# A fourth place for weights in the first four pairs of each layer, and the pooling mixer's loads issued by GpSimd as the fifth pair begins

## The chip, the cores and the metric

The kernel runs on one core of one Trainium2 chip. A core has five engines that run their own instruction streams and meet at semaphores: TensorE (PE, matrix products), VectorE (DVE), ScalarE (ACT), GpSimd (POOL) and SyncE (SP), which here only issues transfers. Transfers are carried by 16 DMA engines, which every issuing engine shares. The metric is the time of the whole program on the device in microseconds; the program before takes 1523.58 us (median of 3 runs, 1522.99 to 1528.08).

## The reference

Two transformer layers over 520 tokens of width 1024 (512 of a prompt, 8 of a sample), all in float32. Layer 0 mixes tokens with dilated attention and a gated linear recurrence, layer 1 with a causal mean pool. Behind each mixer stands a hierarchical mixture of experts, and that is what the change is about:

```
h = rmsnorm(x, norm_ffn[layer])
x = x + hier_moe(h, ...)                  # top 1 of 4 groups, then top 2 of its 8 experts: 32 experts a layer
expert_block: jnp.dot(jax.nn.silu(jnp.dot(xb, w1[eb])) * jnp.dot(xb, w3[eb]), w2[eb])
pool_mixer:   mixed = win_sum / cnt - hf   # windows 2, 4, 8, 16 in four channel groups of 256
              outs.append(jnp.einsum('btc,cd->btd', mixed, w_groups[gi]));  concat(outs) * scale
```

Each expert has w1 and w3 (1024 x 512) and w2 (512 x 1024), 2 MB each in float32. With 520 tokens and two experts for each, nearly every expert has some rows, and all 64 experts' weights (403 MB) are read once.

## The kernel before

All memory on the chip is handled by hand: one tensor `arena` (28,000 and some words in each partition, `at(lo, ...)` is a view at word `lo`) and one tensor `ring` of six slots of `PIECE` = 4096 words in each partition. In the mixture the experts are taken two at a time: 16 pairs a layer (`PAIRS`), each with three *pieces*, w1, w3 and w2 of both experts, 4 MB each. A piece fills two neighbouring slots of `ring`, one for each expert, so `ring` has three *places*: w1 always goes to the first, w3 to the second, w2 to the third.

SyncE issues the pieces (`load`, line 677). The first three of a layer go as soon as their slots are free of what was there before; each later one waits for the piece that stood in the same place one pair earlier: w1 for `w1_used`, w3 for `h_done`, w2 for `y_done`. TensorE adds 1 to each of these at the end of the products that read the piece.

In a pair (`pair`, from line 2271) TensorE multiplies 64 gathered token rows of each expert by w1 and w3 (line 2125, 32 products of 128x512 for each), turns the token rows of the next pair (`turn`, line 2268, 8 transposes), turns the gated product (line 2285), and multiplies by w2 (line 2135, 32 products). VectorE and ScalarE copy and gate between these steps. GpSimd gathers the token rows (line 769, from the table `hn_rows` in device memory) and scatters the results (line 775, to `y_rows`). In its loop round i it first waits until the rows of pair i+1 are turned and gathers those of pair i+2, then waits for the results of pair i and scatters them. All that GpSimd issues goes through one queue (q0 in the profile), all that SyncE issues through q1, all that ScalarE issues through q10.

Ahead of the first pair of a layer stand the last router steps, the stores of the normed rows to `hn_rows` (GpSimd, line 784, one for each of five tiles of tokens) and the first gather.

Layer 1's mixer needs constants and weights of its own (called *the mixer's loads* below): a table `c_pool` (128 rows of 6.4 KB), `state_pool` (120 rows of 4 KB), `pool_scale` and `norm_mix` (each spread to 128 partitions, 4 KB), and four `pool_w` of 256 rows of 1 KB. ScalarE issues these eight transfers (lines 1117 to 1122) in layer 0 when the output projection is done, just before the mixture. Seven of them land in words 0 to 2048 and 22216 to 26888 of `arena`, one in `gain[0]`. VectorE multiplies `pool_w` by the scale (line 1702) after the first pair of layer 0.

## Time and profile before

| what | value |
|---|---|
| time, median of 3 runs | 1523.58 us (1522.99 to 1528.08) |
| the profiled execution, whole | 1524.23 us |
| its span | 1522.4 us |
| mixture of layer 0, first pair's products to last results | 436.1 to 921.7 us |
| mixture of layer 1, first pair's products | from 1012.4 us |
| moved by DMA | 493.46 MB, 324 GB/s over the span |
| DMA rate inside a mixture | 424 and 425 GB/s |
| TensorE busy | 83% of the span |

The span is the time from the first to the last instruction that the profiler recorded; what is left of the execution's time, 1.8 us, lies around it. The profile cuts the span into 40 slices of 38 us: from slice 13 to 24 (layer 0) and again from 29 to 38 (layer 1) the 16 DMA engines are busy all the time. How one reads it: where DMA is full and TensorE is not, the transfers set the pace, and a change is worth what it does to the bytes of that stretch or to the moment at which it starts.

### The profile page before, as it was taken

The page shows a single profiled execution, that of the slowest core. Times are in us where ns is not written, and L with a number is a line of the kernel's source. Part 1 is how long each engine was busy: PE and PEld are TensorE (multiplying, and loading weights), DVE is VectorE, ACT ScalarE, POOL GpSimd, SP SyncE. Part 2 cuts the span into 40 slices and gives each one's busy share as a digit, 9 for nine tenths or more (in the row PEclk, how much of TensorE's full clock was granted, in tenths as well). Part 3 has the DMA queues.
Part 4 walks back from the last instruction along what each step waited for, and adds up shares of the span by engine and source line. Part 5 has one row for each costly group of instructions (what it writes and reads, how often), then busy time and mean ns, then how long its engine had stood idle before and what let it go on. Part 6 is the DMA issues. An engine that isn't in the chain of part 4 may idle for free.

```text
span 1522.4 us, 14447 instructions
## 1 busy us (share of the span) xinstructions
PE 1264.8 (83%) x5792; PEld 617.7 (41%) x5792; DVE 358.6 (24%) x807; ACT 249.3 (16%) x442; POOL 81.1 (5%) x94
## 2 busy tenths in 40 slices
PE   6989899999878787787888689978878777887885
PEld 3679776644533232222322236743223222232221
DVE  2064487421431001000100007341000100010006
ACT  3243553332200000000000003310000000000002
POOL 1000000000001000000000000000000000000000
PEclk9999999999969999999999999769989999999998
DMA  9344656426269999999999999129999999999994
GB/s 349 87 101 140 211 154 211 114 77 249 110 234 429 427 427 427 428 427 427 426 424 427 428 413 372 70 102 423 428 427 428 428 427 428 427 426 424 427 415 167
DMA packets 74782, 493.46 MB, mean 324 GB/s; under 512 B 16827, under 2 KB 22619, under 8 KB 49645
## 3 DMA queue, kind: packets, MB, share of 16 engines
q1 hardware_dynamic: 57152, 449.35, 71.9%
q0 software_dynamic: 12928, 34.18, 6.9%
q10 hardware_dynamic: 4661, 9.38, 1.8%
q8 instruction: 26, 0.43, 0.1%
q14 instruction: 15, 0.12, 0.0%
HBM read 480.80 MB, written 36.56 MB: 340 GB/s over the span
## 4 chain that ended last, share of the span: by engine, by line
PE 47%; DMA 44%; DVE 4%; issue 2%; ACT 2%; ACTq 0%; SPq 0%; DVEq 0%; POOLq 0%
DMA ring<-in_moe_w 41%; PE ps L2125 19%; PE ps L1799 5%; PE ps L1806 5%; PE ps L2058 3%; PE ps L2135 3%; PE ps L2115 1%; DMA ring<-in_w_in 1%; PE ps L1848 1%; PE ps L2163 1%; PE ps L2096 1%; PE ps L2310 1%; DMA hn_rows<-arena 1%; PE ps L1829 1%; DVE arena L1292 1%
## 5 line engine op out<-in xcount | busy, mean ns | idle before, releaser
L2125 PE MATMUL ps<-ring,arena 128*64 128x512 f32 x2048 | 494.4, 640 | 149.2 <-DMA ring<-in_moe_w 146.5
L2125 PEld LDWEIGHTS ps<-ring,arena 128*64 128x64 f32 x2048 | 152.1, 147 | 487.5 <-issue 291.1
L2135 PE MATMUL ps<-ring,arena 128*64 128x512 f32 x1024 | 229.9, 601 | 26.7 <-issue 16.6
L1673 DVE TENSOR_TENSOR arena<-arena,ps 128x512 f32<-128x512 f32 x32 | 22.0, 688 | 815.4 <-ACT arena L1128 815.4
L2135 PEld LDWEIGHTS ps<-ring,arena 128*64 128x64 f32 x1024 | 85.4, 138 | 149.2 <-issue 139.2
L1799 PE MATMUL ps<-arena,ring 128*128 128x260 f32 x512 | 119.2, 392 | 0.9 <-ACT arena L852 0.9
L1128 ACT ACTIVATE arena<-ps 128x512 f32<-128x512 f32 x32 | 19.1, 597 | 571.6 <-PE ps L2125 571.6
L1799 PEld LDWEIGHTS ps<-arena,ring 128*128 128x128 f32 x512 | 98.5, 196 | 18.1 <-issue 1.7
L1134 ACT ACTIVATE arena<-ps,arena 128x1024 f32<-128x1024 f32 x32 | 35.6, 1114 | 313.3 <-PE ps L2135 313.3
L1806 PE MATMUL ps<-ring,arena 128*128 128x512 f32 x192 | 86.1, 594 | 0.9 <-DMA ring<-in_w_in 0.9
L769 POOL DMA_INDIRECT arena<-hn_rows,arena x32 | 32.3, 1011 | 561.9 <-PE ps L2268 544.6
L2058 PE MATMUL ps<-ring,arena 128*128 128x512 f32 x128 | 58.3, 610 | 0.0
L1806 PEld LDWEIGHTS ps<-ring,arena 128*128 128x128 f32 x192 | 35.3, 190 | 38.6 <-issue 36.8
L775 POOL DMA_INDIRECT y_rows<-arena x30 | 31.7, 1056 | 328.6 <-ACT arena L1134 328.6
L2268 PEld LDWEIGHTS ps<-arena 128*128 128x128 f32 x256 | 31.9, 193 | 27.5 <-issue 24.3
L2268 PE MATMUL ps<-arena 128*128 128x128 f32 x256 | 38.5, 296 | 3.0 <-DMA arena<-hn_rows,arena 3.0
L1685 DVE TENSOR_TENSOR arena<-ps,arena 128x1024 f32<-128x1024 f32 x32 | 38.9, 1215 | 6.5 <-PE ps L2268 6.5
L2285 PE MATMUL ps<-arena 128*128 128x128 f32 x128 | 23.9, 309 | 17.0 <-DVE arena L1673 17.0
L2058 PEld LDWEIGHTS ps<-ring,arena 128*128 128x128 f32 x128 | 24.3, 195 | 27.9 <-issue 27.9
L835 ACT ACTIVATE arena<-arena 128x1024 f32<-128x1024 f32 (+1 forms) x25 | 26.3, 1051 | 43.3 <-DVE arena L1530 24.3
L1678 DVE COPY arena<-ps 128x512 f32<-128x512 f32 x32 | 22.1, 692 | 26.9 <-PE ps L2285 26.9
L2285 PEld LDWEIGHTS ps<-arena 128*128 128x128 f32 x128 | 17.8, 208 | 24.5 <-DVE arena L1673 24.5
(288 smaller groups left out, 942.6 us busy)
## 6 DMA issues: line engine op xcount, KB each, us to landing
ring<-in_moe_w SPq DMA_DIRECT2D x96, 4096.0 KB, 22.8
ring<-in_w_in SPq DMA_DIRECT2D x7, 2048.0 KB, 20.3
y_rows<-c_zero POOLq DMA_DIRECT2D x2, 4160.0 KB, 18.1
ring<-y_rows SPq DMA_DIRECT2D x8, 1024.0 KB, 14.2
arena<-in_x_prompt SPq DMA_DIRECT2D x8, 512.0 KB, 5.8
ring<-in_w_out SPq DMA_DIRECT2D x2, 2048.0 KB, 12.6
hn_rows<-arena POOLq DMA_DIRECT2D x8, 512.0 KB, 3.3
arena<-i_rows SPq DMA_DIRECT2D x8, 256.0 KB, 7.3
```

The lines of the kernel that those rows point to most:

```text
L769: pool.indirect_dma_start(out=to, out_offset=None, in_=hn_rows[l][:, :], in_offset=bass.IndirectOffsetOnAxis(ap=slots, axis=0), bounds_che ...
L775: pool.indirect_dma_start(out=rows[:, :], out_offset=bass.IndirectOffsetOnAxis(ap=slots, axis=0), in_=of, in_offset=None, bounds_check=2 * ...
L835: link(nc.scalar.activation(junk_[0:n], x_, ACT.Square, accum_out=r_))
L1134: nc.scalar.activation(yst, ps[:, 5:7, :].rearrange("p a b -> p (a b)"), ACT.Copy, scale=scale).then_inc(y_out, 1)
L1685: V.tensor_tensor(xgT, ps[:, 0:2, :].rearrange("p a (k c) -> p (a k) c", k=4), wide(gain_of_rows[:, l, :], [P, KC, 2 * CAP], 2), ALU.mult) ...
L1799: last = T.matmul(ps[:, piece % 2, 0:HALF], w1v[:, slot, k, m * P:(m + 1) * P], hT[:, k, part * HALF:(part + 1) * HALF], start=(k == 0), s ...
L1806: last = T.matmul(ps[:, piece % 2, :], hT[:, k, m * P:(m + 1) * P], w1v[:, slot, k, :], start=(k == 0), stop=(k == KC - 1))
L2058: last = T.matmul(ps[:, b + c, :], catT[:, k, t * P:(t + 1) * P], w1v[:, WOUT_SLOT + c, k, :], start=(k == 0), stop=(k == KC - 1))
L2125: last = T.matmul(ps[r_, 2 + j, :], xgT[:, k, r_], w1v[:, slot, k, :], start=(k == 0), stop=(k == KC - 1))
L2135: last = T.matmul(ps[r_, 5 + c, :], hactT[:, k, r_], w2v[:, piece_slot(half, 2), k, c * 512:(c + 1) * 512], start=(k == 0), stop=(k == FC ...
L2268: last = T.transpose(ps[:, k // 4, (k % 4) * P:(k % 4 + 1) * P], xg[:, k:D:KC], ident)
L2285: t_ = T.transpose(ps[:, 4, k * P:(k + 1) * P], hact[:, k:FE:FC], ident)
```

## The change

Four things are changed.

1. The arena gives a fourth place, `fourth`: words 0 to 4096 for one expert's weights and 22216 to 26312 for the other's. It is used by pieces 3, 7 and 11 of a layer, counted from 0: in the first four pairs (`TURNS`) piece n = 3i + j goes to place n mod 4, and from the fifth pair on to place j as before. A piece in the fourth place is issued as two transfers of 2 MB.
2. So that the places change, the first loads of a layer are written out: piece 3 (w1 of the second pair) is issued right behind the first three, in layer 1 once the mixer's last product is done (`pool_done`); pieces 4 to 14 wait for the piece four before them; from piece 15 on each waits for the one three before it, as before. On TensorE four pairs are written out instead of one, then the loop.
3. The mixer's loads have to leave the fourth place free, so they are issued by GpSimd in its round i = 3 of layer 0, behind the scatter of the fourth pair's results and a wait for `y_done` of four pairs.
4. VectorE's multiplication of `pool_w` by the scale moves from before its loop to the middle of it (before round 8). A small table of the router, `ecmp`, moves within the arena.

```diff
-        ecmp = at(2048, NOV, NE)
+        ecmp = at(26900, NOV, NE)
+        fourth = [at(lo, PIECE) for lo in (0, 22216)]
+        TURNS = 4
...
+        def slot_at(i, j):
+            return (3 * i + j) % 4 if i < TURNS else j
+
+        def weights(slot, half):
+            return fourth[half] if slot == 3 else ring[:, 2 * slot + half, :]
+
+        def landed(l, i, j, turned):
+            if turned and slot_at(i, j) == 3:
+                return 32 * (3 * l + (3 * i + j) // 4 + 1)
+            if turned:
+                return 16 * ((PAIRS - 1) * l + (3 * i + j) // 4 + 1)
+            return 16 * ((PAIRS - 1) * l + i)
...
-            def load(l, i, j, before):
+            def load(l, i, j, slot, before):
                 if before is not None:
-                    sp.wait_ge((w1_used, h_done, y_done)[j], before)
+                    sp.wait_ge((w1_used, h_done, y_done)[before[0]], before[1])
+                rows = pair_rows(("moe_w1", "moe_w3", "moe_w2")[j], l, i)
+                if slot == 3:
+                    for half in range(2):
+                        sp.dma_start(fourth[half], rows[:, half, :]).then_inc(wt_in[slot], 16)
+                else:
+                    sp.dma_start(ring[:, 2 * slot:2 * slot + 2, :], rows).then_inc(wt_in[slot], 16)
...
-                with sp.Fori(1, PAIRS) as i:
+                if l == 1:
+                    sp.wait_ge(pool_done, TILES)
+                load(l, 1, 0, 3, None)
+                for n in range(4, 3 * (TURNS + 1)):
+                    i, j = n // 3, n % 3
+                    load(l, i, j, slot_at(i, j), ((n - 4) % 3, PAIRS * l + (n - 4) // 3 + 1))
+                with sp.Fori(TURNS + 1, PAIRS) as i:
                     for j in range(3):
-                        load(l, i, j, PAIRS * l + i)
+                        load(l, i, j, j, (j, PAIRS * l + i))
...
                     if i + 1 < PAIRS:
                         pool.wait_ge(y_out, PAIRS * l + i + 1)
                         scatter(y_rows[l], yst, yslot[:, i:i + 1], y_stored)
+                    if l == 0 and i == TURNS - 1:
+                        pool.wait_ge(y_done, TURNS)
+                        pool.wait_ge(state_stored, 16 * HEADS)
+                        pool.dma_start(at(22216, 1536 + 64), consts["c_pool"]).then_inc(pool_in, 16)
...
+                        for g in range(NG):
+                            pool.dma_start(poolw[:, g], a["pool_w"][0, g].rearrange("(k p) c -> p k c", p=P)).then_inc(pool_in, 16)
...
-                if l == 0:
-                    act.wait_ge(wo_done, 2 * TILES + 1)
-                    act.wait_ge(state_stored, 16 * HEADS)
-                    act.dma_start(at(22216, 1536 + 64), consts["c_pool"]).then_inc(pool_in, 16)
...
+                with dve.Fori(1, PAIRS // 2) as i:
+                    gated(i, False)
+                    columns(i + 1, False)
                 if l == 0:
                     dve.wait_ge(pool_in, 16 * (4 + NG))
                     link(V.tensor_tensor(poolw, poolw, wide(pscale...), ALU.mult))
-                with dve.Fori(1, PAIRS - 1) as i:
+                with dve.Fori(PAIRS // 2, PAIRS - 1) as i:
...
                 turn(0, True)
-                pair(0, True, False)
-                turn_members(range(NT))
-                with pe.Fori(1, PAIRS - 1) as i:
-                    pair(i, False, False)
+                base = (0, 1, 2)
+                for i in range(TURNS):
+                    pair(i, i == 0, False, [slot_at(i, j) for j in range(3)], True)
+                    if i == 0:
+                        turn_members(range(NT))
+                with pe.Fori(TURNS, PAIRS - 1) as i:
+                    pair(i, False, False, base, False)
```

What SyncE has in a row at the start of layer 0's mixture, before the change (the three rows with 128x2x4096 are one piece each; the loop over the other 15 pairs begins at the branch):

```order
L669 DMA arena<-in_x_sample 8x1024
L677 DMA ring<-in_moe_w1 128x2x4096
L677 DMA ring<-in_moe_w3 128x2x4096
L677 DMA ring<-in_moe_w2 128x2x4096
L704 UNCONDITIONAL_BRANCH
```

and with it (each row with arena and x2 is a piece in the fourth place, as two transfers):

```order
L693 DMA ring<-in_moe_w1 128x2x4096
L693 DMA ring<-in_moe_w3 128x2x4096
L693 DMA ring<-in_moe_w2 128x2x4096
L691 DMA arena<-in_moe_w1 128x4096 x2
L693 DMA ring<-in_moe_w3 128x2x4096
L693 DMA ring<-in_moe_w2 128x2x4096
L693 DMA ring<-in_moe_w1 128x2x4096
L691 DMA arena<-in_moe_w3 128x4096 x2
```

The pieces keep their sequence w1, w3, w2; the fourth stands directly behind the third and, in layer 0, has no wait of its own.

What GpSimd has in a row in layer 0 from the gather of the fifth pair's token rows on, before the change (rows with hn_rows are gathers, rows with y_rows scatters of results):

```order
L769 DMA arena<-hn_rows,arena 128x1024
L775 DMA y_rows<-arena 1040x1024
L769 DMA arena<-hn_rows,arena 128x1024
L775 DMA y_rows<-arena 1040x1024
L769 DMA arena<-hn_rows,arena 128x1024
```

and with it:

```order
L791 DMA arena<-hn_rows,arena 128x1024
L797 DMA y_rows<-arena 1040x1024
L791 DMA arena<-hn_rows,arena 128x1024
L797 DMA y_rows<-arena 1040x1024
L827 DMA arena<-c_pool 128x1600
L828 DMA arena<-in_state_pool 120x1024
L829 DMA arena<-in_pool_scale 128x1024
L830 DMA arena<-in_norm_mix 128x1024
L832 DMA arena<-in_pool_w 128x2x256 x4
L791 DMA arena<-hn_rows,arena 128x1024
```

The eight transfers left ScalarE and now stand between the scatter of the fourth pair and the gather of the seventh pair's token rows.

## Rows read from the trace of the kernel before

**Rows 1.** The page: span; TensorE's busy time and share; DMA by 40 slices, in tenths.
```profile
span 1522.4 us, 14447 instructions
...
PE 1264.8 (83%) x5792; PEld 617.7 (41%) x5792; DVE 358.6 (24%) x807; ACT 249.3 (16%) x442; POOL 81.1 (5%) x94
...
DMA  9344656426269999999999999129999999999994
```

**Rows 2.** The page: the chain that ended last, shares of the span by line.
```profile
DMA ring<-in_moe_w 41%; PE ps L2125 19%; PE ps L1799 5%; PE ps L1806 5%; PE ps L2058 3%; PE ps L2135 3%; PE ps L2115 1%; DMA ring<-in_w_in 1%; PE ps L1848 1%; PE ps L2163 1%; PE ps L2096 1%; PE ps L2310 1%; DMA hn_rows<-arena 1%; PE ps L1829 1%; DVE arena L1292 1%
```

**Rows 3.** Stretches: stretch and length; busy us (instructions) by engine; clock, DMA share, GB/s.
```profile
446.00:906.00 460.00, 364.82 (x1635) 134.10 (x1633) 40.72 (x48) 26.95 (x31) 30.66 (x29) 0.96 1.00 425
...
1021.00:1490.00 469.00, 376.64 (x1663) 137.64 (x1657) 39.52 (x49) 27.54 (x32) 29.17 (x29) 0.95 1.00 424
```

**Rows 4.** Timeline of SyncE from 430 us: start, duration, instructions merged.
```profile
446.36 18.55 SPq L677 DMA_DIRECT2D ring<-in_moe_w  x3
```

**Rows 5.** Timeline of TensorE, layer 0: start, duration, line; idle before and its releaser.
```profile
436.06 16.95 PE L2125 MATMUL ps<-ring,arena 128*64 128x512 f32 x64 [1.32 <-DVE arena L1685]
...
594.19 7.09 PE L2125 MATMUL ps<-ring,arena 128*64 128x512 f32 x32 [3.70 <-DMA ring<-in_moe_w]
601.21 1.15 PE L2268 MATMUL ps<-arena 128*128 128x128 f32 x8
...
604.28 7.09 PE L2135 MATMUL ps<-ring,arena 128*64 128x512 f32 x32 [0.83 <-DMA ring<-in_moe_w]
615.06 8.78 PE L2125 MATMUL ps<-ring,arena 128*64 128x512 f32 x32 [3.70 <-DMA ring<-in_moe_w]
625.46 7.09 PE L2125 MATMUL ps<-ring,arena 128*64 128x512 f32 x32 [1.61 <-DMA ring<-in_moe_w]
```

**Rows 6.** DMA issues 446 to 906 us, then 446 to 447.5: KB each, us to landing.
```profile
ring<-in_moe_w SPq DMA_DIRECT2D x45, 4096.0 KB, 23.1
...
arena<-hn_rows,arena POOLq DMA_INDIRECT x14, 11.2
...
ring<-in_moe_w SPq DMA_DIRECT2D x1, 4096.0 KB, 12.2
```

**Rows 7.** Timeline of SyncE up to 420 us: its first three pieces, merged.
```profile
352.45 56.44 SPq L677 DMA_DIRECT2D ring<-in_moe_w  x3
```

**Rows 8.** The chain in order of time, ahead of layer 0's first pair: start, us, what.
```profile
414.41 10.41 DMA hn_rows<-arena
...
425.68 7.04 DMA arena<-hn_rows,arena
```

**Rows 9.** Timeline of TensorE, the start of layer 1's mixture.
```profile
982.00 5.01 PE L2115 MATMUL ps<-arena 128*8 128x256 f32 x16
...
1012.35 15.54 PE L2125 MATMUL ps<-ring,arena 128*64 128x512 f32 x64 [1.32 <-DVE arena L1685]
```

**Rows 10.** Timeline of GpSimd there: the last store and the first gather.
```profile
997.14 0.54 POOL L784 DMA_DIRECT2D hn_rows<-arena  x1 [3.31 <-ACT arena L1064]
1004.23 1.08 POOL L769 DMA_INDIRECT arena<-hn_rows,arena  x1 [6.54 <-DVE arena L1642]
```

**Rows 11.** DMA issues in 1004 to 1010 us: KB each, us to landing.
```profile
arena<-hn_rows,arena POOLq DMA_INDIRECT x1, 4.1
```

**Rows 12.** DMA queue of ScalarE in 412 to 432 us: packets, MB, share.
```profile
q10 hardware_dynamic: 1608, 3.37, 47.4%
```

**Rows 13.** DMA queues in 365 to 375 us: packets, MB, share of 16 engines.
```profile
q1 hardware_dynamic: 206, 3.38, 82.7%
q0 software_dynamic: 175, 0.65, 16.1%
```

**Rows 14.** DMA queue of GpSimd in 194 to 200 us, one transfer of 128x512.
```profile
q0 software_dynamic: 80, 0.26, 13.9%
```

**Rows 15.** Timeline of GpSimd from 535 us, pairs 3 and 4 counted from 0.
```profile
551.62 1.01 POOL L775 DMA_INDIRECT y_rows<-arena  x1 [9.35 <-ACT arena L1134]
571.90 1.01 POOL L769 DMA_INDIRECT arena<-hn_rows,arena  x1 [19.27 <-PE ps L2268]
```

More of the change, by code:

```diff
@@ L456, in build @@
         y_final = sem("y_final")
-        wt_in = [sem(f"wt_in{j}") for j in range(3)]
+        wt_in = [sem(f"wt_in{j}") for j in range(4)]
         w1_used = sem("w1_used")
@@ L2117, in maps, with products, results @@
                 last.then_inc(pool_done, 1)
-            def products(j, slots):
+            def products(j, pieces):
+                mats = [w.rearrange("p (k f) -> p k f", k=KC) for w in pieces]
                 for k in range(KC):
-                    for half, slot in enumerate(slots):
+                    for half, w in enumerate(mats):
                         r_ = slice(half * CAP, (half + 1) * CAP)
-                        last = T.matmul(ps[r_, 2 + j, :], xgT[:, k, r_], w1v[:, slot, k, :],
+                        last = T.matmul(ps[r_, 2 + j, :], xgT[:, k, r_], w[:, k, :],
                                         start=(k == 0), stop=(k == KC - 1))
                 return last
-            def results(halves):
+            def results(pieces):
+                mats = [w.rearrange("p (k d) -> p k d", k=FC) for w in pieces]
                 for c in range(2):
                     for k in range(FC):
-                        for half in halves:
+                        for half, w in enumerate(mats):
                             r_ = slice(half * CAP, (half + 1) * CAP)
-                            last = T.matmul(ps[r_, 5 + c, :], hactT[:, k, r_], w2v[:, piece_slot(half, 2), k, c * 512:(c + 1) * 512],
+                            last = T.matmul(ps[r_, 5 + c, :], hactT[:, k, r_], w[:, k, c * 512:(c + 1) * 512],
                                             start=(k == 0), stop=(k == FC - 1))
@@ L2269, in turn, with pair @@
                     last.then_inc(x_turned, 1)
-                def pair(i, first, last):
+                def pair(i, first, last, slots, turned):
                     pe.wait_ge(xT_ready, PAIRS * l + i + 1)
@@ L2276, in pair @@
                     for j in range(2):
-                        pe.wait_ge(wt_in[j], 16 * PAIRS * l + 16 * i + 16)
-                        products(j, (piece_slot(0, j), piece_slot(1, j))).then_inc((w1_used, h_done)[j], 1)
+                        pe.wait_ge(wt_in[slots[j]], landed(l, i, j, turned))
+                        products(j, [weights(slots[j], half) for half in range(2)]).then_inc((w1_used, h_done)[j], 1)
                     if not last:
@@ L2286, in pair @@
                     t_.then_inc(hact_turned, 1)
-                    pe.wait_ge(wt_in[2], 16 * PAIRS * l + 16 * i + 16)
+                    pe.wait_ge(wt_in[slots[2]], landed(l, i, 2, turned))
                     pe.wait_ge(hactT_ready, PAIRS * l + i + 1)
@@ L2291, in pair @@
                         pe.wait_ge(y_out, PAIRS * l + i)
-                    results((0, 1)).then_inc(y_done, 1)
+                    results([weights(slots[2], half) for half in range(2)]).then_inc(y_done, 1)
                 def turn_members(tiles):
@@ L2321, in experts @@
                 n_over = pe.value_load(tables[l][0:1, NOV:NOV + 1], min_val=0, max_val=NOV)
-                pair(PAIRS - 1, False, True)
+                pair(PAIRS - 1, False, True, base, False)
                 with pe.If(n_over > 0):
@@ L2338, in experts @@
                             pe.wait_ge(over_step[l], over_count(j, COLUMNS))
-                            products(0, OVER_SLOT[0:1])
-                            products(1, OVER_SLOT[1:2]).then_inc(over_step[l], 1)
+                            products(0, [ring[:, OVER_SLOT[0], :]])
+                            products(1, [ring[:, OVER_SLOT[1], :]]).then_inc(over_step[l], 1)
                             pe.wait_ge(over_step[l], over_count(j, GATED))
@@ L2346, in experts @@
                             pe.wait_ge(over_step[l], over_count(j, ACT_COLUMNS))
-                            results((0,)).then_inc(over_step[l], 1)
+                            results([ring[:, OVER_SLOT[2], :]]).then_inc(over_step[l], 1)
                             pe.wait_ge(over_step[l], over_count(j, OUT))
```

15 lines of the change are left out of this document (4 added, 11 removed).

## The prediction, written before the change was run

> **What bounds the kernel now.** I read the page first. TensorE is busy for 83% of the span, and DMA stands at nine tenths or more in slices 13 to 24 and 29 to 38 [rows 1]; the chain that ended last is for 41% a wait for pieces of experts' weights [rows 2]. The table of stretches then says how full: from 446 to 906 us and from 1021 to 1490 us the 16 DMA engines are busy all the time at 425 and 424 GB/s, while TensorE works 365 of 460 and 377 of 469 us [rows 3]. Both mixtures are bound by the bytes that pass. So each layer's mixture lasts as long as this: the moment at which the unbroken stream begins, and the bytes in it.
>
> The stream begins when TensorE has read the first w1, not when the mixture's first pieces are there: SyncE's first issue of it stands at 446.36 us [rows 4], 10.3 us behind the first product at 436.06 [rows 5]. Until then three pieces have been loaded and the weights' queue has no place to fill. Once it runs, a piece lands 23.1 us after its issue, against 12.2 for the first, which finds an empty queue [rows 6]: a piece waits about 11 us behind an older one. That reserve is what may be lost without harm.
>
> **A fourth place, both layers.** Piece 3 can now be loaded before TensorE starts, so 44 pieces and not 45 are left for the stream. 4096 KB are 4.19 MB, at 425 GB/s 9.9 us in each layer, if the stream still begins with the first w1 read and has no gap. In the first four pairs a piece waits for the one four before it, which asks for nothing later than now. At the hand-over piece 15 waits for piece 12; TensorE needs 7.1 us for a piece's products [rows 5] and DMA 9.9 to bring one, so TensorE is waiting by then, and piece 12 has been read long before piece 14 has landed. I cost the hand-over at nothing; its cover is the 11 us above.
>
> **Layer 0's start.** Piece 3 is issued right behind piece 2, at about 409 us (352.45 + 56.44, [rows 7]), so q1 has 8.4 MB, some 20 us of work, and the mixer's loads are no longer beside it. The last store to hn_rows (issued at 414.4) took 10.41 us and the first gather 7.04 [rows 8]; gathers in the stream take 11.2 [rows 6]. The gather now runs beside q1 nearly to its end (8.4 MB, two stores and itself, about 432 us), where the mixer's loads on ScalarE's queue ended at about the same time before. I take +1.5 us, between -0.6 (the store is faster with one rival queue fewer) and +4 (the gather takes the stream's 11.2).
>
> **Layer 1's start.** Piece 3 goes at the mixer's last product, which ends at 987.0 us [rows 9], and is some 10 us of work beside the last stores, until about 1001. The last store is issued at 997.1 and the gather at 1004.2, which had waited for VectorE and not for the store [rows 10]; it takes 4.1 us there [rows 11] and is not slowed any more, since q1 is empty. Two 512 KB stores stand ahead of the last one: 16 rows for each DMA engine, each after one weight row of 16 KB, so all is done at about 1002 to 1003.5, just in time. I take +0.4 us, from 0 to +4.
>
> **The mixer's loads, bytes.** They ran ahead of the stream and cost nothing but contention there; now they are in it. In 412 to 432 us they were 3.37 MB and 47.4% of 16 engines for 20 us [rows 12], that is 9.5 us; by their bytes at 425 GB/s it is 7.9. I take 8.7. It is what DMA loses whoever issues them. That ScalarE no longer issues them ahead of the gate exponential is worth nothing: the first pair waits for the store and the gather.
>
> **The mixer's loads, their place in the queue.** This is the uncertain term. GpSimd's queue is served in order, and behind these loads stands the gather of the seventh pair's rows. TensorE needs it in the sixth pair, at 601.2 us [rows 5]. How does q0 get on beside the weights? In 365 to 375 us q1 moved 206 packets and q0 175, q1's of 16 KB and q0's of 4 KB [rows 13]: turn by turn, one packet each. A weight packet takes 0.61 us at a sixteenth of 425 GB/s. So the number of packets decides, not the bytes. The first four loads have 32 rows for each DMA engine, the eight completions are 8, and pool_w has 64 rows of 1 KB. GpSimd's transfer of 128 rows of 2 KB was 80 packets [rows 14], that is 64 for the data and 16 completions, so two rows went as one packet of 4 KB. If pool_w is packed to 4 KB too, it is 16 packets and the sum 56; by two rows 72; by single rows, as on ScalarE's queue, 104. With 0.61 us for each turn and 9.5 for their own time: 44, 53 or 73 us.
>
> The scatter ahead of them was issued at 551.6 [rows 15], now some 10 - 1.5 us earlier; the loads begin at about 545 and end at 589, 598 or 618. The gather then needs its own 7 us: rows are there at 596, 605 or 625. By then the mixer's bytes have given back the advance, so TensorE asks at about 601 as before. In the first case nothing waits. In the second TensorE stalls 4 us, but SyncE has two pieces issued, those which TensorE took at 615.1 and 625.5 [rows 5], so q1 is busy to 623, and the results of the sixth pair (3.1 us after the rows, 7.1 long) are done at 615: no loss. I take nothing for this term, from 0 to +12 (below).
>
> The Trainium skill bears on just this count: DMA: Bandwidth & Descriptors, section "SWDGE vs HWDGE vs iDMA", says that GpSimd's descriptors are grouped into packets of preferably no more than 4096 bytes and that an engine changes queues only between packets. By that the first count would hold; for rows of 2 KB the trace agrees (80 packets), for 1 KB no row shows it.
>
> **The sum.** Layer 0: +1.5 - 9.9 + 8.7 = +0.3. Layer 1: -9.9 + 0.4 = -9.5. Together -9.2 on the profiled execution's 1524.23 us (span 1522.4 and 1.8 around it): 1515.0. The median stands 0.65 lower, so 1514.4 us. In the likeliest case the ends are: layer 0 -0.6 - 9.9 + 7.9 = -2.6 to +4 - 9.9 + 9.5 = +3.6, layer 1 -9.9 to -7; not all ends together, 1510.5 to 1519.
>
> VectorE's product with pool_w in the middle of its loop costs nothing: its engine works 41 of 460 us [rows 3]. The written-out pairs on TensorE add no work.
>
> **Rivals.** First, slower: the loads clog GpSimd's queue. pool_w goes row by row, 104 turns, and rows for the seventh pair land at 625. q1 has run dry at 623, and since w2 of the sixth pair is read only at 635, its queue stands still to about 637, less 2 us of q0's own traffic: 12 us lost. The time is 1514.4 + 12 = 1526.5, and if TensorE comes back from its 24 us of waiting at the lower clock, as at the start of pair 0 (16.95 us for 64 products against 7.09 for 32 [rows 5]) or worse at half speed for its results (+7), 1533. It decides once the loads need more than about 60 us; q1's two pieces in reserve end it from above. For it: ScalarE's queue had 1608 packets [rows 12]. Against: [rows 14]. Chance 0.13, half of it above 1528.2.
>
> Second: piece 3 delays layer 1's start. If the last stores land late and the gather goes out 4 us later, 1518.4. For it: the 10.41 us of the store in layer 0, which had weights beside it; against: 7 us between the last store and the gather. 0.07.
>
> Third: the advance is given back at the hand-over, because TensorE with two or three pieces still unread keeps a place too long; then layer 1 gains nothing and layer 0 pays the mixer's bytes: 1534. Against it, TensorE works 24 us in a pair of 31 (365 and 460 us for 15 pairs, [rows 3]). 0.03.
>
> Fourth: the mixer's loads are cheaper than their bytes, in gaps that the stream's 425 GB/s do not show: 1508. 0.02.
>
> **Chances.** The forecast 0.75. A difference of 0.3% (4.6 us, so 1519.0 and 1528.2) is about what can be told from none. Faster by more: the forecast, a little less than all, 0.74, half of the second, the fourth: 0.79. Slower by more: half of the first and the third: 0.09. Within: 0.12. The range reaches from 1510.5 to 1522, which leaves the first and third rival out.
>
> **What would show it.** In the stretches of both layers DMA at 424 to 427 GB/s without a break, and the time from the first products to the last results 9 to 10 us shorter than now in layer 1, but about equal in layer 0. The issue of piece 3 at about 409 and 987 us. q0 in 545 to 590 us with some 890 packets and 3.4 MB; pool_w's packets near 4 KB. The gather of the seventh pair's rows landing before 602. The prediction is wrong if q1 shows a gap near 620 to 640, if TensorE stalls long on that gather, if the first gather of layer 1 waits for a store and not for VectorE, or if the first product of layer 0 stands later than 440.

## The result and the profile after

In the same session the kernel before took 1527.1 us (median of 12 runs, 1522.99 to 1531.48) and the changed kernel 1523.05 us (median of 12, 1517.35 to 1525.34). The ratio is 0.9966 [0.9954, 0.9979]: 5.2 us less, between 3.2 and 7.0. The three runs shown ahead of the prediction had a median of 1523.58, 3.5 us under that of all 12, so the ratio tells more than the distance to the forecast. Faster it is, by 5.2 us and not by the 9.2 of the sum, and the median stands 1 us above the stated range. (Counted from 1527.1, the same range would have ended at 1525.5, and the median would lie inside it.)

The page of the changed kernel: span; busy shares; TensorE's granted clock and the DMA share in 40 slices; queues; the chain that ended last.

```profile
span 1521.0 us, 14369 instructions
...
PE 1271.0 (84%) x5792; PEld 623.2 (41%) x5792; DVE 358.3 (24%) x807; ACT 249.4 (16%) x442; POOL 85.1 (6%) x102
...
PEclk9999999999969998999999999769999999999998
DMA  9344656426269999999999998349999999999993
...
q1 hardware_dynamic: 57248, 449.35, 72.2%
q0 software_dynamic: 13824, 37.59, 7.4%
...
DMA ring<-in_moe_w 38%; PE ps L2151 20%; PE ps L1824 6%; PE ps L1831 5%; PE ps L2162 4%; PE ps L2083 3%; PE ps L2140 1%; DMA hn_rows<-arena 1%; DMA ring<-in_w_in 1%; PE ps L1873 1%; DMA arena<-hn_rows,arena 1%; PE ps L2190 1%; PE ps L2121 1%; PE ps L2337 1%; PE ps L1854 1%
```

The share of the wait for pieces went from 41 to 38% [rows 2], and a gather ahead of the mixtures (arena<-hn_rows,arena) came into the chain. The two spans differ by only 1.4 us; they began differently, though: SyncE's first piece was issued at 352.45 us before [rows 7] and at 354.48 after, in work that the change does not touch (over all profiles of this case it lies between 350.5 and 357.6). So I compare stages, each counted from the end of the one before:

| us | before | after | after, again | forecast |
|---|---|---|---|---|
| first piece issued, to layer 0's first product | 83.61 | 84.58 | 84.78 | +1.5 |
| to layer 0's last matmuls (20 of 128x512) | 486.99 | 489.35 | 489.34 | -1.2 |
| to layer 1's first product | 89.30 | 90.78 | 90.27 | +0.4 |
| to the start of the last instruction | 506.56 | 498.33 | 498.67 | -9.9 |

("After, again" is a second set of runs of the same kernel, shown last among the experiments.) The changed kernel won 8.2 us in the last stage and lost 4.8 in the three before it. Layer 0's start lost 1.0 us where 1.5 were expected. The chain of the changed kernel there, in order of time (start, us, what), answers to [rows 8]:

```profile
416.44 10.53 DMA hn_rows<-arena
...
427.84 7.89 DMA arena<-hn_rows,arena
```

The store takes 10.53 us as against 10.41, the gather 7.89 as against 7.04. At the start of layer 1 the chain runs through the store, which it did not before [rows 10]. GpSimd's timeline there, changed kernel (start, duration, line; idle time ahead and what ended it):

```profile
995.81 0.53 POOL L806 DMA_DIRECT2D hn_rows<-arena  x1 [16.36 <-ACT arena L1096]
998.97 0.53 POOL L806 DMA_DIRECT2D hn_rows<-arena  x1 [2.62 <-ACT arena L1096]
1002.53 0.54 POOL L806 DMA_DIRECT2D hn_rows<-arena  x1 [3.03 <-ACT arena L1096]
1011.28 1.09 POOL L791 DMA_INDIRECT arena<-hn_rows,arena  x1 [8.22 <-DMA hn_rows<-arena]
```

The last store's landing, before and then changed kernel (KB, us from issue to landing):

```profile
hn_rows<-arena POOLq DMA_DIRECT2D x1, 32.0 KB, 2.1
hn_rows<-arena POOLq DMA_DIRECT2D x1, 32.0 KB, 7.9
```

The last store landed 7.9 us after its issue; before it landed in 2.1. The gather's releaser is now hn_rows<-arena, 8.75 us behind the store's issue instead of 7.09 [rows 10].

### The profile page after: what moved, and what is told of

It is laid out like the page before. It is cut to its first block, busy times and chain, and to the rows that moved or that the text cites. A ratio compares the mean times of both kernels' runs of the same rounds, so it can differ in the third digit from the quotient of the medians.

```text
span 1521.0 us, 14369 instructions
## 1 busy us (share of the span) xinstructions
PE 1271.0 (84%) x5792; PEld 623.2 (41%) x5792; DVE 358.3 (24%) x807; ACT 249.4 (16%) x442; POOL 85.1 (6%) x102
## 4 chain that ended last, share of the span: by engine, by line
PE 50%; DMA 41%; DVE 4%; issue 2%; ACT 2%; SPq 0%; ACTq 0%; DVEq 0%; POOLq 0%
DMA ring<-in_moe_w 38%; PE ps L2151 20%; PE ps L1824 6%; PE ps L1831 5%; PE ps L2162 4%; PE ps L2083 3%; PE ps L2140 1%; DMA hn_rows<-arena 1%; DMA ring<-in_w_in 1%; PE ps L1873 1%; DMA arena<-hn_rows,arena 1%; PE ps L2190 1%; PE ps L2121 1%; PE ps L2337 1%; PE ps L1854 1%
## 5 line engine op out<-in xcount | busy, mean ns | idle before, releaser
L2151 PE MATMUL ps<-ring,arena 128*64 128x512 f32 x1920 | 471.9, 649 | 136.0 <-DMA ring<-in_moe_w 133.3
L2151 PEld LDWEIGHTS ps<-ring,arena 128*64 128x64 f32 x1920 | 146.6, 149 | 457.4 <-issue 281.4
L2162 PE MATMUL ps<-ring,arena 128*64 128x512 f32 x960 | 215.6, 601 | 27.9 <-issue 17.4
L2162 PEld LDWEIGHTS ps<-ring,arena 128*64 128x64 f32 x960 | 79.5, 138 | 143.3 <-issue 133.4
L1831 PE MATMUL ps<-ring,arena 128*128 128x512 f32 x192 | 86.1, 594 | 1.1 <-DMA ring<-in_w_in 1.1
L2295 PEld LDWEIGHTS ps<-arena 128*128 128x128 f32 x256 | 32.0, 193 | 32.0 <-issue 23.5
L2151 PE MATMUL ps<-arena 128*64 128x512 f32 x128 | 28.3, 594 | 0.0
```

Source lines behind the costliest of these rows:

```text
L1831: last = T.matmul(ps[:, piece % 2, :], hT[:, k, m * P:(m + 1) * P], w1v[:, slot, k, :], start=(k == 0), stop=(k == KC - 1))
L2151: last = T.matmul(ps[r_, 2 + j, :], xgT[:, k, r_], w[:, k, :], start=(k == 0), stop=(k == KC - 1))
L2162: last = T.matmul(ps[r_, 5 + c, :], hactT[:, k, r_], w[:, k, c * 512:(c + 1) * 512], start=(k == 0), stop=(k == FC - 1))
L2295: last = T.transpose(ps[:, k // 4, (k % 4) * P:(k % 4 + 1) * P], xg[:, k:D:KC], ident)
```

## Experiments

Each edit is against the changed kernel unless said otherwise. Ratios are to the kernel before, whose median was 1528.0, 1527.4 or 1528.0 us in the three sessions.

**One layer at a time.** A list says in which layers the fourth place is used; with layer 1 alone the mixer's loads also go back to ScalarE, ahead of the gate exponential.

```diff
+        FOUR = (1,)
...
-                load(l, 1, 0, 3, None)
+                if l in FOUR:
...
+                    load(l, 1, 0, 3, None)
...
-                    if l == 0 and i == TURNS - 1:
...
-                        pool.dma_start(at(22216, 1536 + 64), consts["c_pool"]).then_inc(pool_in, 16)
...
+                    act.wait_ge(wo_done, 2 * TILES + 1)
...
+                    act.dma_start(at(22216, 1536 + 64), consts["c_pool"]).then_inc(pool_in, 16)
```

> The fourth place in layer 1 alone; layer 0 and the mixer's loads (on ScalarE, ahead of the mixture) as in the kernel before. Theory A, from the two profiles: the stream of layer 1 is shorter by 9.0 us from its first issue to the last results, but starts 1.4 to 2.2 us later because the last store to hn_rows has weights beside it: about -7 us against before (ratio 0.9954). Theory B, the forecast's own terms: -9.5 us (0.9938). Theory C, that the difference between the two profiles is mostly run-to-run: anything from -4 to -10 without its start being later. In the profile A wants the last store to land some 8 us after its issue and not 2, and the first gather to be released by it.

Measured: 0.9934 [0.9913, 0.9955], 1517.71 us. The last stage is 496.9 us, layer 0 as before (83.8 and 487.0), layer 1's start 2.2 us longer (91.5). The signs of theory A are there: the first gather waits for the last store, which landed 7.1 us after its issue. The gain of 10.1 us, between 6.9 and 13.3, holds both theories; the stages of the one profiled execution give 7.3.

The other half has `FOUR = (0,)` and leaves the loads on GpSimd's queue.

> The fourth place in layer 0 alone, with the mixer's loads on GpSimd in round 3; layer 1 with three places. Theory A: the mixer's loads cost about 12 us in the stream and not 8.7, the start is 1 us later, the place gives 9 to 9.9 back: +2.5 to +3.5 us against before (ratio 1.0016 to 1.0023). Theory B, the forecast: +0.3 us (1.0002). Both say that it does not pay in layer 0; A wants under 427 GB/s in the stretch in which both queues have work.

Measured: 1.0015 [0.9998, 1.0031], 1529.16 us; the last stage is 506.8, layer 0's 488.7. So the gain is all layer 1's. Layer 0's half costs 2.3 us, between -0.3 and +4.7, where the sum had +0.3. Layer 1's start, which this edit leaves as it was before, took 86.1 us and not 89.3: TensorE's granted clock was 0.83 in 30 us of the mixer (963 to 993 us), where the kernel before had 0.72 (955 to 985). So the stage between the layers can differ by 3 us between executions for that reason alone.

**The first gather ahead of piece 3.** SyncE waits for the first pair's rows before it issues the piece, in both layers.

```diff
+                if l in (0, 1):
+                    sp.wait_ge(xg_in, 16 * PAIRS * l + 16)
                 load(l, 1, 0, 3, None)
```

> The changed kernel, but SyncE issues the fourth piece only when the first gather of the layer has landed, so that the stores and the gather have the DMA engines for themselves. Theory A: both layers' first products come 1 to 2 us earlier (last store in layer 1 about 2 us instead of 8), and the fourth piece, 10 us long, still lands before the first w1 is read some 13 us later: 2 to 3 us faster than the changed kernel, about -7.5 us against before (0.995). Rival: the fourth piece now stands beside the second gather and is just ending when the stream could begin, so the stream begins later by what was won: no difference from the changed kernel (0.9966).

Measured: 0.9936 [0.991, 0.9962], 1518.49 us, some 4.6 us under the changed kernel, though the two intervals overlap (0.9954 to 0.9979 there). Layer 0's start is 81.25 us, layer 1's 89.3, the other two 487.9 and 495.8. The starts alone are 3.3 and 1.5 us shorter. The profiled execution took 1510.19 us, next to the fastest of the six (1510.17 to 1523.56), so its other two stages flatter it. GpSimd's timeline of this kernel at both starts:

```profile
423.62 1.10 POOL L793 DMA_INDIRECT arena<-hn_rows,arena  x1 [8.99 <-DVE arena L1666]
...
1000.84 1.09 POOL L793 DMA_INDIRECT arena<-hn_rows,arena  x1 [6.55 <-DVE arena L1666]
```

Both gathers wait for VectorE and not for a store; in the kernel before only layer 1's did [rows 8], [rows 10]. Piece 3 was issued at 1005.16 us and not at 992.43, and hardly anything was lost by it: from the first product to the start of the last pair's w3 products this kernel takes 469.4 us in layer 0 and 457.0 in layer 1, the changed kernel 469.1 and 457.2. So the changed kernel's delays at both starts come from piece 3 beside the small transfers.

**Where the mixer's loads stand.** First without them in layer 0's stream: SyncE issues them at the layer's end, behind the loads of the results, and VectorE scales pool_w after the first pooled rows.

```diff
+                if l == 1:
+                    sp.wait_ge(state_stored, 16 * HEADS)
+                    sp.dma_start(gain[0], a["norm_mix"][1:2, :].partition_broadcast(P).rearrange("p a d -> p (a d)")).then_inc(gain_in, 16)
...
+                    sp.dma_start(prev[0:NB * KEEP], a["state_pool"][0].rearrange("b r d -> (b r) d")).then_inc(consts_in, 16)
...
+                    dve.wait_ge(pool_in, 16 * (1 + NG))
...
-                        pool.dma_start(at(22216, 1536 + 64), consts["c_pool"]).then_inc(pool_in, 16)
```

> The changed kernel, but the mixer's loads are issued by SyncE at the end of layer 0, behind the loads of its results and ahead of layer 1's first weights; VectorE scales pool_w right before the first map. Theory A: layer 0's stream is rid of 3.4 MB and of the mixing with a second queue, 11 to 12 us; of this 1 to 3 us come back because the mixer of layer 1 waits for its constants: 8 to 11 us faster than the changed kernel, -12 to -16 us against before (0.9895 to 0.992). Rival: the end of layer 0 is on the critical path and the loads, 8 us long behind the results' 10, hold up layer 1's mixer by as much as the stream gains: no difference from the changed kernel.

Measured: 0.9923 [0.9895, 0.995], 1514.86 us. Layer 0's stage falls from 489.35 to 478.4 us, and the one behind it grows to 98.5: the loads now hold up the mixer, by 3.1 us in the wait shown below; the rest of the 7.7 us was not followed up. TensorE's timeline of this kernel:

```profile
894.80 8.78 PE L2147 MATMUL ps<-ring,arena 128*64 128x512 f32 x32 [3.49 <-DMA ring<-in_moe_w]
...
927.06 3.32 PE L2116 MATMUL ps<-arena 128*128 128x128 f32 x14 [3.07 <-DMA arena<-in_state_pool]
```

Then in the same place of the stream, but in SyncE's queue, between pieces 14 and 15. A theory that weights' and GpSimd's packets mix badly expects a gain here; one in which only the bytes count expects none.

```diff
+                if l == 0:
+                    sp.wait_ge(y_done, TURNS)
...
+                    sp.dma_start(at(22216, 1536 + 64), consts["c_pool"]).then_inc(pool_in, 16)
...
-                        pool.dma_start(at(22216, 1536 + 64), consts["c_pool"]).then_inc(pool_in, 16)
```

> The changed kernel, but SyncE issues the mixer's loads in its own queue between piece 14 and piece 15 of layer 0, so that weights and loads are never mixed and GpSimd's queue holds gathers and scatters alone. Theory D, that the loads cost what they cost by their bytes and by one slow transfer (state_pool, 120 rows) on whatever queue: as the changed kernel, ratio 0.9966, layer 0's mixture about 489 us from its first product to the final rows' products (before 487.0), and the gather of the seventh pair back at 11 us from issue to landing. Theory E, that two queues taking turns cost rate: layer 0's mixture 2 to 3 us shorter, ratio 0.995, no stretch under 420 GB/s.

Measured: 0.9966 [0.9946, 0.9986], 1521.65 us, layer 0's stage 489.0. The same as the changed kernel. For the time the queue does not matter here, the transfers do. The stretches of this kernel (stretch and length; busy us and instructions by engine; clock, DMA share, GB/s), and then of the changed one:

```profile
558.00:562.00 4.00, 4.00 (x20) 1.22 (x18) 0.00 (x0) 0.00 (x0) 0.00 (x0) 0.95 1.01 421
562.00:566.00 4.00, 2.83 (x20) 1.67 (x17) 1.52 (x3) 0.60 (x1) 1.01 (x1) 1.00 1.01 293
566.00:570.00 4.00, 4.00 (x20) 1.69 (x22) 0.99 (x1) 0.00 (x0) 0.00 (x0) 1.00 1.03 292
...
574.00:620.00 46.00, 27.99 (x118) 9.94 (x120) 2.51 (x3) 2.08 (x3) 3.02 (x3) 0.81 1.01 428
```

```profile
563.00:567.00 4.00, 3.60 (x22) 1.84 (x18) 0.72 (x2) 0.60 (x1) 0.36 (x1) 1.00 1.02 328
567.00:571.00 4.00, 0.29 (x2) 0.29 (x4) 1.79 (x2) 0.00 (x0) 0.73 (x1) 0.93 1.03 330
...
607.00:700.00 93.00, 72.67 (x319) 26.27 (x319) 9.04 (x9) 4.54 (x5) 6.05 (x6) 0.93 1.01 427
```

In both, some 8 us run at 292 to 330 GB/s with the DMA engines fully busy. In the changed kernel this is (427 - 329) / 427 of 8 us, 1.8 us lost, beyond the bytes' 8. The state's rows are next in turn there. Over the whole of the loads' time, the kernel before and then the changed one:

```profile
541.00:607.00 66.00, 49.47 (x234) 18.75 (x236) 6.85 (x8) 3.42 (x4) 5.05 (x5) 1.00 1.01 427
541.00:607.00 66.00, 48.57 (x192) 15.80 (x189) 3.20 (x4) 3.42 (x4) 8.26 (x11) 0.87 1.01 410
```

That is (427 - 410) / 427 of 66 us, 2.6 us lost beyond the bytes, of which the slow stretch is 1.8.

**Is it state_pool?** Its load is put last of the eight.

```diff
-                        pool.dma_start(prev[0:NB * KEEP], a["state_pool"][0].rearrange("b r d -> (b r) d")).then_inc(pool_in, 16)
...
+                        pool.dma_start(prev[0:NB * KEEP], a["state_pool"][0].rearrange("b r d -> (b r) d")).then_inc(pool_in, 16)
```

> The changed kernel, but state_pool's load (120 rows of 4 KB) is issued last of the eight and not second. In three profiles the rate fell to 292 to 375 GB/s for 8 us some 16 to 24 us after the loads began, which is when state_pool's rows had their turn. Theory D: the hole moves to 35 to 55 us after the start of the loads, and 16 to 24 us after it the rate is over 410. Rival: it stays where it is (then it belongs to the first load's end or to the gather issued at that moment). Time as the changed kernel either way (0.9966).

Measured: 0.9975 [0.9954, 0.9995], 1521.84 us. The slow stretch has moved with it. The stretches of this kernel:

```profile
568.00:588.00 20.00, 14.67 (x62) 4.38 (x58) 0.00 (x0) 1.11 (x1) 1.04 (x1) 0.91 1.01 416
588.00:592.00 4.00, 0.00 (x0) 0.00 (x0) 0.00 (x0) 0.00 (x0) 0.00 (x0) 1.00 1.06 349
592.00:596.00 4.00, 3.46 (x10) 1.08 (x12) 0.00 (x0) 0.00 (x0) 0.00 (x0) 0.57 0.97 307
```

Then its 120 rows are split into 112 and 8, if it was the odd number of rows:

```diff
-                        pool.dma_start(prev[0:NB * KEEP], a["state_pool"][0].rearrange("b r d -> (b r) d")).then_inc(pool_in, 16)
+                        pool.dma_start(prev[0:112], a["state_pool"][0].rearrange("b r d -> (b r) d")[0:112]).then_inc(pool_in, 16)
+                        pool.dma_start(prev[112:120], a["state_pool"][0].rearrange("b r d -> (b r) d")[112:120]).then_inc(pool_in, 16)
```

> The changed kernel, but state_pool's 120 rows are loaded as 112 and 8. Theory F, that the hole in the rate belongs to the form of 120 rows (it came with this transfer in its second place, in its last place and in SyncE's queue): the hole is gone, every 4 us stretch of the loads is over 395 GB/s, and layer 0's mixture is 1.5 to 2.5 us shorter than with one transfer (489.0 to 489.4 us there): ratio 0.995 to 0.9965. Rival: it belongs to the rows' source in memory or to their place in the arena; then the hole is as before and the time too (0.9966).

Measured: 0.9948 [0.9929, 0.9968], 1521.70 us, layer 0's stage 488.9, and the rate in 565 to 577 us was 347, 330 and 381 GB/s. The split does not mend the slow stretch. The lower ratio is not shown to be its doing: in the profiled execution the last stage, which the split does not touch, took 494.5 us where the changed kernel has 498.3. What makes this transfer slow, where its rows come from or where they go, was not told apart and stays open.

**More packets in the queue.** The clog of the first rival, made on purpose: pool_w is loaded a second time, to words that nothing reads, behind the other loads.

```diff
+                        for g in range(NG):
+                            pool.dma_start(at(2048 + 512 * g, 2, 256), a["pool_w"][0, g].rearrange("(k p) c -> p k c", p=P)).then_inc(pool_in, 16)
```

> The changed kernel with pool_w loaded a second time, to words 2048 to 4096 of the arena that nothing reads before the layer's end: 256 KB four times more behind the loads and ahead of the seventh pair's gather, 64 packets and 16 completions for each 256 KB by the count in the changed kernel. Theory G, the reserve of two pieces: packets take turns with weights, so the gather lands 20 turns or some 15 us later and TensorE waits 12 to 17 us instead of 1, but the weights' queue still has its two pieces until 12 us after TensorE asks; DMA stands still for 0 to 8 us, and the rest of the cost is the bytes, 2.5 us: 3 to 9 us slower than the changed kernel, ratio 0.9985 to 1.0025, with a dip in the DMA share near 620 to 640 us. Rival, that the bytes alone count: 2.5 us slower, 0.998, no dip.

Measured: 1.0023 [1.0005, 1.0041], 1532.83 us, 9.2 above the changed kernel in that session (1523.62). TensorE's timeline of this kernel, then its stretches:

```profile
623.65 1.97 PE L2297 MATMUL ps<-arena 128*128 128x128 f32 x8 [15.15 <-DMA arena<-hn_rows,arena]
625.42 1.06 PE L2314 MATMUL ps<-arena 128*128 128x128 f32 x4
627.31 9.17 PE L2164 MATMUL ps<-ring,arena 128*64 128x512 f32 x32 [0.83 <-issue]
```

```profile
618.00:630.00 12.00, 5.52 (x20) 3.38 (x22) 1.82 (x2) 0.00 (x0) 1.02 (x1) 0.50 0.99 417
630.00:634.00 4.00, 4.00 (x18) 1.36 (x16) 0.00 (x0) 0.00 (x0) 0.00 (x0) 0.81 0.37 152
634.00:638.00 4.00, 4.00 (x20) 1.40 (x18) 0.00 (x0) 1.11 (x1) 0.00 (x0) 1.00 0.24 67
638.00:642.00 4.00, 4.00 (x22) 1.52 (x20) 0.00 (x0) 0.00 (x0) 1.00 (x1) 1.00 0.93 360
```

TensorE waits 15 us for the gather, q1 runs dry at about 631, and DMA loses (1 - 0.37 + 1 - 0.24 + 1 - 0.93) x 4 = 5.8 us; the copy's 1.05 MB are 2.5 more. That is 8.3 of the 9.2, and layer 0's stream, as it is cut in the next section, is 8.0 us longer than in the changed kernel. The rival's chain is real. It begins to cost between a wait of 3.8 us for this gather, which the repeat of the changed kernel shows without a break in the stream, and one of 15. TensorE's timeline of the repeat:

```profile
607.38 1.15 PE L2295 MATMUL ps<-arena 128*128 128x128 f32 x8 [3.78 <-DMA arena<-hn_rows,arena]
```

**Both remedies.** The fourth place in layer 1 alone, the first gather ahead of piece 3, and ScalarE's loads behind the first gather and the gate exponential; against the kernel of the first experiment:

```diff
+                    sp.wait_ge(xg_in, 16 * PAIRS * l + 16)
                     load(l, 1, 0, 3, None)
...
-                    act.wait_ge(wo_done, 2 * TILES + 1)
+                    act.wait_ge(xg_in, 16)
```

> The fourth place in layer 1 alone, its piece issued when layer 1's first gather has landed; layer 0 with three places, and the mixer's loads by ScalarE once layer 0's first gather has landed, in the 14 us in which DMA is idle before the first w1 has been read. From the stretches: layer 0 starts 2.4 us earlier and its stream keeps its length; layer 1 starts as before and is 9.9 us shorter: -12 us against before (0.992). Rival: the loads (8 to 10 us) are still under way when the stream begins and cost there what they gave: -10 us (0.9935).

Measured: 0.9905 [0.9882, 0.9929], 1512.28 us; stages 79.6, 487.7, 89.3, 495.0. Layer 0's start is 4.0 us shorter than before, and was 2.4 shorter with the gather first: the mixer's loads beside the last store and the first gather had cost something all along. How much of it is theirs, and how much the earlier gate exponential's, was not separated.

Then late loads with the gather first, norm_mix early by ScalarE, c_pool as the first and state_pool as the last of the late loads; against the late loads above:

```diff
-                    sp.dma_start(gain[0], a["norm_mix"][1:2, :].partition_broadcast(P).rearrange("p a d -> p (a d)")).then_inc(gain_in, 16)
+                    sp.dma_start(at(22216, 1536 + 64), consts["c_pool"]).then_inc(consts_in, 16)
...
+                if l in (0, 1):
+                    sp.wait_ge(xg_in, 16 * PAIRS * l + 16)
...
+                if l == 0:
+                    act.dma_start(gain[0], a['norm_mix'][1:2, :].partition_broadcast(P).rearrange('p a d -> p (a d)')).then_inc(gain_in, 16)
```

> Late loads and gather first together, with norm_mix's row loaded early and state_pool's last: the fourth place in both layers, its piece issued after the first gather, the mixer's loads by SyncE behind layer 0's results. Both layers' streams 9.9 us shorter, the start of layer 0 2.4 us earlier, against 4 to 8 us that the mixer of layer 1 waits for its constants: -14 to -18 us against before (0.988 to 0.991). Rival: the wait for constants is as long as in the run before, where the stage between the layers was 8 to 9 us longer, and what gather first gave in the changed kernel was the run's own luck: -12 us (0.992).

Measured: 0.9883 [0.9858, 0.9908], 1508.22 us; stages 79.9, 480.4, 91.2, 493.7. And with state_pool split as well:

```diff
+                    sp.dma_start(prev[0:112], a["state_pool"][0].rearrange("b r d -> (b r) d")[0:112]).then_inc(iv_in, 16)
+                    sp.dma_start(prev[112:120], a["state_pool"][0].rearrange("b r d -> (b r) d")[112:120]).then_inc(iv_in, 16)
```

> The fastest version so far (mixer's loads at the end of layer 0, fourth piece after the first gather; 0.9883) with the same split. Theory F: the stage between the layers loses its stretch at 279 to 354 GB/s, layer 1's first weights come some 2 us earlier, but nothing waits for them: 0 to 1 us, ratio 0.988. Rival: the mixer of layer 1 waits for the loads, and the split brings 2 us, 0.987.

Measured: 0.9877 [0.9852, 0.9902], 1511.05 us, not to be told from the one without the split. Both beat the kernel before by 18 us and the changed kernel by 13.

**The changed kernel once more**, unedited, for its spread.

> The changed kernel once more, on the same chip as the others, so that single stretches can be told from a run's own luck. By the measured ratio 0.9966; by the stretches: 84.6 us from the first issue of weights to layer 0's first products, 489 to the final rows' products, 89 to 91 to layer 1's first products, 497 to 499 to the last instruction.

Measured: 0.996 [0.9939, 0.9982], 1523.62 us (12 runs, 1512.97 to 1531.92).

## Why the prediction was wrong in size

The path was the forecast one: the mixtures are bound by DMA, and the place takes its bytes out of the stream. Three steps of the sum failed: the mixer's loads, sized at 8.7 us, cost 10.6; layer 1's start, sized at +0.4, cost 1.5, because the first gather waited for a store; and TensorE's clock at the ends of the mixtures, which the sum put at nothing, was worth 2.8 us in the pair of profiles.

The sum was -9.2, the stages of the two profiles give -3.4 (one execution each), the ratio -5.2 [-7.0, -3.2]. The profiled execution of the kernel before was 2.9 us under the median of its 12 runs, that of the changed kernel 0.2 under its own, so a part of what the profiles show against the change may be the luck of one execution. To see where the terms went, each mixture is cut at two more points: the first w1 read (SyncE's next issue, as in [rows 4]) and the start of the last pair's w3 products. Between them only the stream counts.

| us | before | layer 1 only | after | late loads | forecast, after - before |
|---|---|---|---|---|---|
| layer 0: first w1 read to last w3 | 458.1 | 458.3 | 459.5 | 448.5 | -9.9 + 8.7 |
| layer 1: the same | 457.5 | 449.0 | 447.5 | 447.4 | -9.9 |

- **The place: right.** In layer 1 it gave 10.0 us in the changed kernel and its repeat, 7.7 to 10.1 over all kernels that have it. In layer 0 it shows where the loads are away: 458.3 (mean of three kernels without it) to 448.65 (mean of three with late loads), 9.7. Piece 3 was issued at 410.97 and 992.43 us, which is 409 and 987 with the later beginning and the stages ahead of it. There is no gap at the hand-over. In layer 0 piece 15 is issued at 552.88 us, just ahead of the slow stretch, so I read it where the loads are away (late loads), and layer 1's, issued at 1133.84, in the changed kernel:

```profile
550.00:580.00 30.00, 24.12 (x106) 8.84 (x106) 2.51 (x3) 1.71 (x2) 2.03 (x2) 0.94 1.01 429
```

```profile
1130.00:1160.00 30.00, 23.28 (x106) 8.53 (x104) 2.51 (x3) 1.71 (x2) 2.03 (x2) 0.94 1.01 426
```

  The third rival is out.
- **The mixer's loads, bytes: the term of the sum that was off most.** I took 8.7 us from 7.9 by bytes and 9.5 by DMA time [rows 12]. The stream of the six kernels that have the fourth place in layer 0, the loads in the stream and piece 3 at once averages 459.25 us, against 448.65 without loads: 10.6. That is 8.0 for their bytes and the 2.6 by which the rate fell below the stream's; 1.8 of these are the slow stretch with state_pool's turn, which no stretch of before shows, since [rows 12] gives one mean over all eight loads. The sign of a stream without a break in layer 0 did not come true. Of layer 0's fourth place nothing is left. The fourth rival (cheaper than their bytes) is out.
- **The loads' place in the queue: right in its result, off in its working.** The page has 896 packets and 3.41 MB more on q0 than before, where I had expected some 890 and 3.4; 56 turns of 16 engines are 896. This is the page before:

```profile
q0 software_dynamic: 12928, 34.18, 6.9%
```

  So pool_w went in packets of 4 KB, the 56 turns of my first count. (The Trainium skill, DMA: Bandwidth & Descriptors, section "SWDGE vs HWDGE vs iDMA", has GpSimd's descriptors grouped into packets of preferably no more than 4096 bytes; the trace agrees now for rows of 1 KB too, in its 896 packets.) Turn by turn held as well. The changed kernel's queues in 570 to 580 us:

```profile
q1 hardware_dynamic: 216, 3.38, 81.9%
q0 software_dynamic: 216, 0.76, 19.2%
```

  But I had left out the scatter ahead of the loads, 9 turns, and let the gather pass in 7 us behind them. The loads landed after 17.7 (c_pool) to 44.5 us (pool_w), and the gather, issued at 566.64, in 39.9 us, at about 606: not at 596, and not before 602, as it should have. The gather's landing, then TensorE's timeline, changed kernel:

```profile
arena<-hn_rows,arena POOLq DMA_INDIRECT x1, 39.9
```

```profile
606.54 1.15 PE L2295 MATMUL ps<-arena 128*128 128x128 f32 x8 [1.11 <-DMA arena<-hn_rows,arena]
...
897.61 7.09 PE L2151 MATMUL ps<-ring,arena 128*64 128x512 f32 x32 [0.83 <-DMA ring<-in_moe_w]
908.16 8.78 PE L2151 MATMUL ps<-ring,arena 128*64 128x512 f32 x32 [3.47 <-DMA ring<-in_moe_w]
...
1476.35 9.77 PE L2151 MATMUL ps<-ring,arena 128*64 128x512 f32 x32 [3.42 <-DMA ring<-in_moe_w]
```

  It waited 1.1 us there, which the reserve of two pieces covered as the prediction said: 427 GB/s from 607 us on.
- **Layer 0's start: right**, +1.0 to +1.2 where +1.5 stood.
- **Layer 1's start: mis-sized**, +1.5 (the profile's; +1.0 to +3.1 over the kernels with piece 3 at once and the mixer not waiting for its loads, but for the one with the loads in SyncE's queue, whose mixer had a clock of 0.83 for 0.72; beside the kernel with layer 0's place alone, which had 0.83 too, it is +0.5) for +0.4. I had all three stores done at 1002 to 1003.5 beside a last issue at 997.1, 5 to 6 us after it. It took 7.9 us, longer than VectorE's 7. The prediction's own sign of being wrong, a first gather that waits for a store, came true: that is the second rival's mechanism, at 1.5 us and not 4. The experiment with the gather first undid it.
- **TensorE's clock at the ends: put at nothing, and the largest miss between the two profiles.** The first w1's products come ahead of the stream and the last pair's w3 at its end, so their length adds to the time, whatever DMA does. The last pair's w3 took 8.78 us in layer 0 and 9.77 in layer 1, where the kernel before shows 7.09 and 8.78. The stretches of these products (the figure ahead of the DMA share is the granted clock), layer 0 and layer 1 of the kernel before, then of the changed one:

```profile
904.50:911.60 7.10, 7.08 (x32) 2.20 (x32) 0.00 (x0) 0.00 (x0) 0.00 (x0) 1.00 0.90 356
1478.70:1487.48 8.78, 8.78 (x32) 2.60 (x32) 0.00 (x0) 0.00 (x0) 0.00 (x0) 0.81 0.94 373
```

```profile
908.16:916.94 8.78, 8.78 (x32) 2.59 (x32) 0.00 (x0) 0.00 (x0) 0.00 (x0) 0.81 0.90 358
1476.35:1486.12 9.77, 9.77 (x32) 2.83 (x32) 0.00 (x0) 0.00 (x0) 0.00 (x0) 0.72 0.97 393
```

  So the same products take longer as the mean clock of the stretch falls from 1.00 of full speed (2.4 GHz throughout) to 0.81 and 0.72 (in part at 1.2 GHz). TensorE had waited 3.2 to 3.5 us for the piece ahead of all four, so that wait does not tell them apart. The stretch from layer 1's first product to the first w1 read was 9.70 us as against 8.88; in layer 0 it was 9.63 as against 10.30. Together +1.7 + 1.0 + 0.8 - 0.7 = 2.8 us. The repeat of the changed kernel has nearly the same four (8.78, 9.86, 9.89, 9.57), but the fastest kernel and the changed kernel with state_pool split both have 8.78 and 7.09 for w3, so this is no fixed price of the fourth place. Why the clock stands where it does at those moments was not tested.

By these terms: starts +1.0 + 1.5, streams +1.3 - 10.0, clock +2.8, together -3.4, as by the stages. The forecast had +1.9, -11.1 and 0: it was 0.6 off in the starts, 2.4 in the streams and 2.8 in the clock. That the ratio gives -5.2 fits a clock term that is smaller over many runs than in this pair; no run shows it apart.

One end of the prediction's range does not follow from its terms: layer 1 with a start 4 us later is -9.9 + 4 = -5.9, not -7. The stated range of 1522 covers it.

The first rival did not happen: pool_w was packed, and its clog had to be made by a second copy.

## What to carry to other kernels

Where DMA bounds a stage, a buffer that lets work start before the stage gives back its bytes over the rate. But a load moved from idle time into the stage costs its whole bus time, and not every load runs at the stream's rate: read its rate beside the stream before it is moved, or move it to where DMA is idle. A large prefetch issued ahead of the small store and gather that open a stage delays them; let it wait for the gather, which here made the two starts 4.8 us shorter in the profile and the median 4.6 us lower, this last with overlapping intervals.

## What the runs showed of the hardware

- GpSimd's queue, in order, beside a stream of 16 KB packets: turn by turn, 216 packets each in 10 us, so 0.74 us for a turn. A gather of 7 to 11 us becomes one of 39.9 behind eight loads of 3.4 MB.
- A store of 32 KB behind two of 512 KB went from 2.1 to 7.9 us with one 4 MB piece beside it.
- state_pool's 480 KB drew the total rate down to 292 to 349 GB/s for about 8 us while all DMA engines were busy, on either queue, early or late, and in one piece or two.
- The same 32 products took 7.09, 8.78 or 9.77 us in the last pair, at a mean granted clock of 1.00, 0.81 and 0.72, in kernels that do the same work there.
